# 25 of 44 feed-forward feature pairs by a seven-product scheme, with weight sums on GpSimd and token sums on VectorE

## What was changed

Eleven of the 22 pairs in the second part and fourteen in the first (from pair 8 in the first, from pair 11 in the second) are made by the Strassen-Winograd scheme. The product of one pair is cut in two in each direction: outputs into `a` and `b`, inputs into two halves of four blocks, tokens into two halves of 384. A pair takes two steps of 768 tokens. A step makes seven products of four matmuls of 128x384 each (28 matmuls), where the plain form of the same work has eight. The sums of weight blocks are made by GpSimd once per pair (four operations of 128x512 in bf16, `ssum`, one of them in place in the weight tile), one pair ahead. The sums of token blocks are made by VectorE once per part (`tsum`, eight operations of 128x1536). The results are put together partly in the PSUM banks, by letting products add up there, and partly on ScalarE (three copies out of PSUM) and VectorE (three additions), with the SiLU (two halves) and the multiplications (two halves) as before. The last of the seven products (`P4`) of a step is made in the middle of the next step. Three loads of modulation rows in the first part are issued after the last pair instead of among the pairs, as their buffers hold sums till then.

```diff
+FIRST7 = {0: 8, 2: 11}
+def steps7(L):
+    return 2 * (NJ - FIRST7[L])
+def group7(L, n):
+    return FIRST7[L] + n // 2, n % 2
...
     for j in range(8):
         on("hid", 0, j, 2)
-    for j in range(8, NJ):
-        for t in range(3):
-            on("hid", 0, j, t)
-        if j % 2 == 0 and j <= 18:
+        on("tsum", 0, j // 4, j % 4)
+        if j >= 6:
+            on("ssum", 0, j + 2)
+    for n in range(steps7(0)):
+        on("seven", 0, n)
+        j, p = group7(0, n)
+        if p and j % 2 == 0 and j <= 18:
             on("ada", j // 2 - 1)
+    on("last7", 0)
...
+    for i, j in enumerate([4 + i for i in range(7)] + [0, 1, 2, 3]):
         on("hid", 2, j, 2)
-    for j in range(11, NJ):
-        for t in range(3):
-            on("hid", 2, j, t)
+        if i >= 3:
+            on("tsum", 2, (i - 3) // 4, (i - 3) % 4)
+        if i >= 9:
+            on("ssum", 2, i + 2)
+    for n in range(steps7(2)):
+        on("seven", 2, n)
+    on("last7", 2)
...
+        spare = [xn[:].rearrange("p a d -> p (a d)"), t1[:].bitcast(BF16), RA[:].bitcast(BF16), RB[:].bitcast(BF16), SS[0][:].bitcast(BF16), U[:, 33792:35840]]
+        junk32, Sf32 = junk[:].bitcast(F32), Sfbf[:].bitcast(F32)
+        t384 = tmp3[:].rearrange("p a e -> p (a e)").rearrange("p (a e) -> p a e", e=384)
+        held7 = {"r1": [t384[:, 0, :], t384[:, 1, :]], "r2": [t384[:, 2, :], t384[:, 3, :]], "r5": [junk32[:, 0:384], Sf32[:, 0:384]]}
+        def tsum_(p, i):
+            if i == 3:
+                return hT[:, 0:4, 768 * p + 384:768 * p + 768]
+            return spare[3 * p + i][:, 0:1536].rearrange("p (k t) -> p k t", t=384)
+        def ssum_(j, i):
+            return spare[3 * (j % 2) + i][:, 1536:2048].rearrange("p (k n) -> p k n", n=128)
...
+            def product(bank, before, left, right, ready, start, *names):
+                for k in range(4):
+                    for x in m.need("pe", *before, *ready):
+                        pe.wait_ge(*x)
+                    mm(ps[:, bank, 0:384], left(k), right(k), start and k == 0, k == 3, *(names if k == 3 else []), again=not start)
+            def half4(L, n, row, col):
+                w = W(("w1", L, group7(L, n)[0]))
+                return lambda k: w[:, (4 * col + k) * 256 + row * 128:(4 * col + k) * 256 + row * 128 + 128]
+            def tok4(L, n, row, col):
+                o_ = 768 * group7(L, n)[1] + 384 * col
+                return lambda k: hT[:, 4 * row + k, o_:o_ + 384]
+            def p4(L, n):
+                j, p = group7(L, n)
+                right = tsum_(p, 2)
+                done = [slots.free(("w1", L, j))] if p else []
+                product(n % 3, (), half4(L, n, 1, 1), lambda k: right[:, k, :], [("c22", L, n), ("tsum", L, p, 2)], False, ("P4", L, n), *done)
+            def seven(L, n):
+                j, p = group7(L, n)
+                name = ("w1", L, j)
+                S1, S2, S4 = (ssum_(j, i) for i in range(3))
+                T1, T2, T3 = tsum_(p, 0), tsum_(p, 1), tsum_(p, 3)
+                bx, before = banks.give(n % 3, 1, ("X", L, n), ("hlo", L, n))
+                product(bx, before, half4(L, n, 0, 0), tok4(L, n, 0, 0), [("w", name)], True, ("P1", L, n))
+                bz, before = banks.give(5 + n % 2, 1, ("Z", L, n), ("c11", L, n))
+                product(bz, before, half4(L, n, 0, 1), tok4(L, n, 1, 0), [], True, ("P2", L, n))
+                by, before = banks.give(3 + n % 2, 1, ("Y", L, n), ("c12", L, n))
+                product(by, before, lambda k: S1[:, k, :], lambda k: T1[:, k, :], [("ssum", L, j, 0), ("tsum", L, p, 0)], True, ("P5", L, n))
+                product(bx, (), lambda k: S2[:, k, :], lambda k: T2[:, k, :], [("ssum", L, j, 1), ("tsum", L, p, 1), ("r1", L, n)], False, ("P6", L, n))
+                if n:
+                    p4(L, n - 1)
+                product(by, (), lambda k: S4[:, k, :], tok4(L, n, 1, 1), [("ssum", L, j, 3), ("r5", L, n)], False, ("P3", L, n))
+                product(bx, (), half4(L, n, 1, 0), lambda k: T3[:, k, :], [("ssum", L, j, 2), ("tsum", L, p, 3), ("r2", L, n)], False, ("P7", L, n))
+            def last7(L):
+                b, before = banks.give(6, 2, ("y_ps", L, 0), ("y_read", L, 0))
+                for kk in range(4):
+                    for half in range(2):
+                        y_mm(L, 0, kk, half, b, before, False)
+                p4(L, steps7(L) - 1)
+                for kk in range(4, NJ):
+                    for half in range(2):
+                        y_mm(L, 0, kk, half, b, before, False)
+                banks.i = 2
...
+            def s12(L, n):
+                for w in m.need("act", ("c12", L, n)):
+                    a.wait_ge(*w)
+                r2 = held7["r2"][n % 2]
+                a.activation(out=r2, in_=r2, func=AF.Silu).then_inc(*m.up("act_tile", ("s12", L, n)))
+            def seven(L, n):
+                plain = [("hid", L, 7 if L == 0 else 3, 2), junk_by[0]] if n < 2 else []
+                x, y_ = ps[:, banks.at(("X", L, n)), 0:384], ps[:, banks.at(("Y", L, n)), 0:384]
+                for w in m.need("act", ("P1", L, n), *plain, *([("hlo", L, n - 2)] if n >= 2 else [])):
+                    a.wait_ge(*w)
+                a.activation(out=held7["r1"][n % 2], in_=x, func=AF.Copy).then_inc(*m.up("act_tile", ("r1", L, n)))
+                if n:
+                    s12(L, n - 1)
+                for w in m.need("act", ("P5", L, n), *([("hhi", L, n - 2)] if n >= 2 else [])):
+                    a.wait_ge(*w)
+                a.activation(out=held7["r5"][n % 2], in_=y_, func=AF.Copy).then_inc(*m.up("act_tile", ("r5", L, n)))
+                for w in m.need("act", ("P6", L, n)):
+                    a.wait_ge(*w)
+                a.activation(out=held7["r2"][n % 2], in_=x, func=AF.Copy).then_inc(*m.up("act_tile", ("r2", L, n)))
+                for w in m.need("act", ("c11", L, n)):
+                    a.wait_ge(*w)
+                r1 = held7["r1"][n % 2]
+                a.activation(out=r1, in_=r1, func=AF.Silu).then_inc(*m.up("act_tile", ("s11", L, n)))
+            def last7(L):
+                s12(L, steps7(L) - 1)
+                junk_by[0] = ("hhi", L, steps7(L) - 1)
...
+            def tsum(L, p, i):
+                lo, hi = slice(768 * p, 768 * p + 384), slice(768 * p + 384, 768 * p + 768)
+                free = [("b_ps", L, 7 if L == 0 else 3, 2) if p else ("b_ps", L, 7 if L == 0 else 10, 1)] if i == 3 else [("pre_ssq", L, 11), ("T_ps", L, 11)]
+                if L == 2:
+                    free += [("st_s", 21), ("Sfbf", 11), ("Sf", 11)]
+                for w in m.need("dve", *[("hT", L, c_) for c_ in range(6 * p, 6 * p + 6)], ("xn", L, 11), *free, *([("tsum", L, p, i - 1)] if i else [])):
+                    v.wait_ge(*w)
+                first, second = ((hT[:, 0:4, hi], hT[:, 0:4, lo]), (hT[:, 4:8, hi], tsum_(p, 0)), (hT[:, 4:8, lo], tsum_(p, 1)), (hT[:, 4:8, hi], hT[:, 0:4, hi]))[i]
+                v.tensor_tensor(out=tsum_(p, i), in0=first, in1=second, op=ALU.subtract).then_inc(*m.up("dve_tile", ("tsum", L, p, i)))
+            def c22(L, n):
+                r5 = held7["r5"][n % 2]
+                for w in m.need("dve", ("P7", L, n), ("r5", L, n)):
+                    v.wait_ge(*w)
+                v.tensor_tensor(out=r5, in0=r5, in1=ps[:, banks.at(("X", L, n)), 0:384], op=ALU.add).then_inc(*m.up("dve_tile", ("c22", L, n)))
+            def mults(L, n):
+                j, p = group7(L, n)
+                for w in m.need("dve", ("s12", L, n), ("c22", L, n)):
+                    v.wait_ge(*w)
+                v.tensor_tensor(out=hidden[:, j, 768 * p + 384:768 * p + 768], in0=held7["r2"][n % 2], in1=held7["r5"][n % 2], op=ALU.mult).then_inc(*m.up("dve_tile", ("hhi", L, n)))
+                for w in m.need("dve", ("P4", L, n), ("s11", L, n)):
+                    v.wait_ge(*w)
+                v.tensor_tensor(out=hidden[:, j, 768 * p:768 * p + 384], in0=held7["r1"][n % 2], in1=ps[:, banks.at(("X", L, n)), 0:384], op=ALU.mult).then_inc(*m.up("dve_tile", ("hlo", L, n)))
+            def seven(L, n):
+                if n:
+                    c22(L, n - 1)
+                r1, r2 = held7["r1"][n % 2], held7["r2"][n % 2]
+                for w in m.need("dve", ("P2", L, n), ("r1", L, n)):
+                    v.wait_ge(*w)
+                v.tensor_tensor(out=r1, in0=r1, in1=ps[:, banks.at(("Z", L, n)), 0:384], op=ALU.add).then_inc(*m.up("dve_tile", ("c11", L, n)))
+                if n:
+                    mults(L, n - 1)
+                for w in m.need("dve", ("P3", L, n), ("r2", L, n)):
+                    v.wait_ge(*w)
+                v.tensor_tensor(out=r2, in0=r2, in1=ps[:, banks.at(("Y", L, n)), 0:384], op=ALU.add).then_inc(*m.up("dve_tile", ("c12", L, n)))
+            def last7(L):
+                c22(L, steps7(L) - 1)
+                mults(L, steps7(L) - 1)
+                t1_by[0] = ("hlo", L, steps7(L) - 1)
...
+            def ssum(L, j):
```

(68 more changed lines are left out.)

## What the kernel has to compute

```python
D_MODEL = 1024
D_FF = ((8 * D_MODEL // 3 + 127) // 128) * 128          # 2816 = 22 blocks of 128

def _swiglu(h, w1, w2):
    a, b = jnp.split(h @ w1, 2, axis=-1)
    return (jax.nn.silu(a) * b) @ w2

def _layer(x, mod, ...):
    hh = _rms(x, g_norm[0]) * (1 + mo(1)) + mo(0)
    x = x + 0.5 * mo(2) * _rms(_swiglu(hh, w_ffn1_in, w_ffn1_out), g_norm[1])
    ...
    hh = _rms(x, g_norm[4]) * (1 + mo(7)) + mo(6)
    x = x + 0.5 * mo(8) * _rms(_swiglu(hh, w_ffn2_in, w_ffn2_out), g_norm[5])
```

## Baseline

| what | before |
|---|---|
| time, median of three | 1308.8 us |
| time of the slowest core in the profiled execution (span) | 1306.1 us |
| spans of the eight cores | 1299.1 to 1306.1 us |
| mean granted TensorE clock, by core | 0.973 to 0.980 |
| TensorE busy | 1216.9 us (93%), 6321 matmuls |
| VectorE busy | 563.4 us (43%) |
| ScalarE busy | 363.0 us (28%) |
| GpSimd busy | 227.5 us (17%) |
| share of the ending chain on TensorE | 80% |

### One profiled run, no edit

How to read it: one execution, slowest core, us unless ns; L and a number is a source line. 1 busy time by engine, 2 the same in 40 slices (tenths; PEclk the granted TensorE clock), 3 DMA queues, 4 the chain that set the end, 5 groups by cost and what they waited for, 6 DMA issues and landing times.

```text
span 1306.1 us, 17670 instructions; the slowest of 8 cores (1299.1 to 1306.1 us)
## 1 busy us (share of the span) xinstructions
PE 1216.9 (93%) x6321; PEld 578.9 (44%) x6321; DVE 563.4 (43%) x865; ACT 363.0 (28%) x545; POOL 227.5 (17%) x395
## 2 busy tenths in 40 slices
PE   5399999999999889988999997898999999999997
PEld 2244444444444435544444443453444444444443
DVE  3535122221453878946633386456545221212222
ACT  3333111111232435642211254253123211111111
POOL 2400111110112213322000143232112010000000
PEclk9599999999999989998999998999999999999999
DMA  8990799998228873244445359756995482231332
GB/s 151 220 201 20 125 172 171 165 144 186 98 97 180 188 169 76 65 81 82 80 71 91 71 188 184 154 102 121 167 188 121 97 143 49 49 52 46 128 113 96
DMA packets 44987, 160.17 MB, mean 123 GB/s; under 512 B 5779, under 2 KB 5979, under 8 KB 44894
## 3 DMA queue, kind: packets, MB, share of 16 engines
q0 software_dynamic: 27312, 97.66, 45.5%
q1 hardware_dynamic: 15862, 55.10, 14.0%
q10 hardware_dynamic: 1728, 6.29, 1.2%
HBM read 231.44 MB, written 25.24 MB: 197 GB/s over the span
## 4 chain that ended last, share of the span: by engine, by line
PE 80%; DVE 7%; DMA 4%; ACT 3%; issue 3%; POOL 2%; DVEq 0%; ACTq 0%; POOLq 0%; SPq 0%
PE ps L498 79%; DMA sb_U<-x_in 2%; DMA sb_W<-w_all 2%; PE ps L580 1%; DVE sb_Sb L1075 1%; DVE sb_bn L1112 1%; DVE sb_bn L1142 1%; ACT sb_xn L860 1%; DVE sb_U L1103 0%; DVE sb_t L995 0%; POOL sb_rst L1232 0%; ACT sb_Sfbf L852 0%; ACT sb_U L838 0%; DVE sb_Sa L1075 0%; DVE sb_U L1128 0%
## 5 line engine op out<-in xcount | busy, mean ns | idle before, releaser
L498 PE MATMUL ps<-sb_hT,sb_W 128*128 128x512 bf16 x2688 | 598.2, 381 | 6.7 <-ACT sb_hT L795 5.5
L498 PEld LDWEIGHTS ps<-sb_hT,sb_W 128*128 128x128 bf16 x2688 | 261.9, 98 | 319.0 <-issue 15.5
L498 PE MATMUL ps<-sb_W,sb_U 128*128 128x512 bf16 (+1 forms) x1312 | 286.4, 380 | 15.7 <-DMA sb_W<-w_all 14.5
L1034 DVE TENSOR_TENSOR sb_U<-sb_tmp,ps 128x512 bf16<-128x512 f32 x132 | 90.6, 687 | 321.0 <-PE ps L498 300.5
L498 PEld LDWEIGHTS ps<-sb_W,sb_U 128*128 128x128 bf16 x1312 | 130.1, 100 | 165.9 <-issue 18.3
L1221 POOL DMA_DIRECT2D sb_W<-w_all x186 | 100.4, 549 | 586.7 <-PE ps L498 563.7
L498 PE MATMUL ps<-sb_W,sb_hT 128*128 128x512 bf16 x768 | 178.2, 389 | 13.3 <-DVE sb_Sb L1075 5.1
L816 ACT ACTIVATE sb_tmp<-ps 128x512 f32<-128x512 f32 x132 | 78.9, 598 | 328.5 <-PE ps L498 320.6
L498 PEld LDWEIGHTS ps<-sb_W,sb_hT 128*128 128x128 bf16 x768 | 75.4, 100 | 104.1 <-issue 23.3
L1020 DVE SCALAR_TENSOR_TENSOR sb_t<-ps,sb_rst,sb_RG 128x1024 f32<-128x1024 f32 x35 | 44.9, 1284 | 147.5 <-POOL sb_rst L1232 146.8
L809 ACT ACTIVATE sb_junk<-ps 128x1024 bf16<-128x1024 f32 x35 | 35.8, 1024 | 197.0 <-PE ps L498 197.0
(11 more groups left out here) (134 smaller groups left out, 741.7 us busy)
## 6 DMA issues: line engine op xcount, KB each, us to landing
sb_W<-w_all POOLq DMA_DIRECT2D x186, 512.0 KB, 12.8
xs<-sb_xb SPq DMA_DIRECT2D x24, 512.0 KB, 2.9
sb_xb<-xs SPq DMA_DIRECT2D x24, 512.0 KB, 4.3
sb_U<-x_in SPq DMA_DIRECT2D x12, 512.0 KB, 23.0
sb_xb<-x_in SPq DMA_DIRECT2D x12, 512.0 KB, 5.2
y_out<-sb_xb SPq DMA_DIRECT2D x11, 512.0 KB, 2.9
sb_RG<-rows_s SPq DMA_DIRECT2D x7, 512.0 KB, 8.2
st_out<-sb_Sb ACTq DMA_DIRECT2D x6, 512.0 KB, 8.3
```

The lines of the kernel that those rows point to most:

```text
L498: ins = pe.matmul(out, lhsT=lhsT, rhs=rhs, start=start, stop=stop)
L1034: v.tensor_tensor(out=hidden[:, j, t * 512:(t + 1) * 512], in0=tmp3[:, i, :], in1=ps[:, banks.at(("b_ps", L, j, t)), :], op=ALU.mult).then ...
```

## Expected

TensorE was taken to bound the kernel where the change acts: 25 pairs at 1.27 us less give 32 us, less 3 to 4 us for starts, waits and row loads leaves 28 to 29 us, so 1280 us, range 1273 to 1292 us.

## Measured

Faster: a run takes 1.1% less time than it did.

The changed kernel stands at a ratio of 0.9887 to the one before (95% interval 0.9865 to 0.9909), which is 1294.0 us against 1308.8 us, a gain of 14.8 us. Two of its four runs were disturbed and are left out, so that the ratio rests on two, 1292.7 and 1296.3 us. Every time of a changed kernel in this text is its ratio times 1308.8 us, and the interval of a ratio is worth 2.3 to 2.9 us on either side.

A forecast was written before the change was run, and what follows sets the result against it.

The forecast's parts named there:

- The saving of a pair: Both feed-forward parts: 56 matmuls of 384 columns replace 48 of 512, so a pair takes 8.96 us, 1.27 us less.
- The engines beside TensorE: Per 4.48 us step, VectorE gets 2.6 us and ScalarE 2.4 us; GpSimd keeps some 2.7 us of room per first-part pair.
- GpSimd waited for TensorE to free slots, so loads run ahead of use: First part: DMA rings at a share of 1.04, but GpSimd waited 131.5 of 167 us, so loads run ahead.
- the later row loads, the starts and short waits together: Taken off the saving: 3 to 4 us for starts of two stretches, short waits between dependent products and later row loads.
- the sums as GpSimd's busy time: GpSimd, per pair of 8.96 us: four weight sums of 1.15 us, 4.6 us, beside the weight issues of 0.54 us each.
- the count of columns: TensorE, 25 pairs: 384-column matmuls at three quarters of 0.213 us, 0.160 us each, give 32 us less.
- The way to a slower kernel that the forecast named: GpSimd's sums slow from 1.15 to about 2.6 us, pair 11 us, end near 1328 us; chance of slower by over 0.2% 0.05.

## Review

### Why the prediction was half right

**Main cause.** The time saved in the first feed-forward part was given back at its end, where TensorE waited for weight tiles. They came late for two reasons of about equal weight: GpSimd issued their loads behind its weight sums, and three row loads and the rope table went to the DMA rings while the last of them were in flight. With both put right the kernel took 1282.8 us instead of 1294.0 us. On core 7 the pairs ended 15.6 us earlier, and the second output block of that part began 0.4 us later than before. Of these 16.0 us, 0.65 us are the last product, which is made after the last pair, and 10.7 us are TensorE's waits for the last four of the eleven output weight tiles. The rest is 4.7 us, of which some 4 us can be counted as low clock: two groups of four matmuls took 1.87 us each instead of 1.02 us, and the 84 matmuls after the last wait took 20.63 us, where 18.3 us is their time at a granted clock of 1.00. With the scheme in the second part alone (11 pairs of 25) the kernel took 1294.1 us, and with all 25 pairs 1294.0 us, each known to some 2.5 us. On the cores other than the slowest the first part did keep something, up to 5 us.

**The saving of a pair: right.** The forecast was 10.2 us down to 8.96 us, 1.27 us less. The 10.2 us came from 33 us divided by the 155 matmuls that touch them, which is a little short: GpSimd's weight issues, which follow the pairs, stand 10.36 us apart before. After, in the stretch of equal steps, four matmuls of 384 columns start every 0.65 us (292.27 after 291.62 us, for instance), 0.1625 us each, so that 56 take 9.10 us: 1.26 us less. The page "TensorE: Matmul & The Clock Gate" of the Trainium skill, section "Back-to-back issue gap", gives N / 2.4 + 2.5 ns, 162.5 ns for 384 columns, as the gap of an isolated matmul, and about 131 ns at 512 columns for a stream of weight loads and matmuls. The trace agrees with the first, but in such a stream: 10.36 us for 48 matmuls of 512 columns are 216 ns each, not 131 ns. Eleven pairs give 13.9 us, less 1.2 us of waiting in the first step, and the kernel with the second part alone gained 14.7 us (12.4 to 17.0 by its interval).

**The engines beside TensorE: right as to their busy time.** The forecast was that the added work of VectorE, ScalarE and GpSimd fits into the time of the products, and it did. In 33 us of the second part's pairs GpSimd was busy 18.69 us and VectorE 20.71 us, with TensorE at 33.00 us. Within the scheme TensorE waited for them only once in each part, 1.2 us in its first step.

**The step that failed: "GpSimd waited for TensorE to free slots, so loads run ahead of use".** The forecast took GpSimd's 131.5 us of waiting as a sign that the DMA rings, at a share of 1.04, would not hold TensorE up. That wait tells that GpSimd's program was not behind; it does not tell how far ahead of use a load lands. Before, no core waited for a weight tile at the end of the first part; after, all eight did, 7.8 to 12.2 us. The DMA share of 1.04 in the stretch from 196 to 229 us of the kernel before was the number to take seriously. The rings carried 163 GB/s over 131 to 320 us before and 164 GB/s after: they were close behind TensorE in the first part. In the kernel before they went idle only about 10 us after the last pair (on core 5 a share of 0.88 from 310 to 320 us and 0.13 from 320 to 330 us, with the last pair over at 309.11 us). A saving of 16 us on TensorE used up that cover, with the loads in the order that they had. The page "DMA: Bandwidth & Descriptors" of the Trainium skill, section "Issuing engines are not separate DMA queues", says that transfers started by different engines run on the same 16 DMA engines and interleave; the runs agree, since with SyncE's loads alone held back TensorE could use the last of GpSimd's weight tiles from 308.34 us instead of 314.55 us on one core.

**Two choices of the change made it worse, and both were in the diff.** The three row loads were moved from among the pairs to the point right after the last pair, where they and the rope table (2.25 MB) take ring time while the last output tiles are in flight. The forecast took off 3 to 4 us for the later row loads, the starts and short waits together. With rows and rope table held back until the last output tile had landed, and nothing else changed, the kernel took 5.9 us less (1288.1 us). How that divides between the rows, which the change had moved, and the table, which it had not, was not tested. And GpSimd, which issues the weight loads in order, now first waits for a product and makes 5 us of sums, so that even loads whose slots were already free stood behind them. The forecast had costed the sums as GpSimd's busy time, 4.6 us out of 8.96, and not as a delay of everything issued after them. With the issues put ahead of the sums the kernel took 1288.5 us; with both edits 1282.8 us. That is a gain of 26 us, where the forecast had 28 to 29 us; so the count of columns was sound, and the two orders account for 11 of the 14 us missed. It also shows that the rate of the rings by itself cost at most a few microseconds here; most of the loss was in what was issued when.

**The low clock: not in the forecast.** While TensorE waited, the granted clock fell from 1.00 to 0.50, the 1.2 GHz level, and was back at 1.00 only in the stretch from 320 us on. Changed kernel, core 7, in slices of 5 us:

```profile
295.00:300.00 5.00, 4.84 (x24) 1.99 (x21) 0.47 (x1) 0.00 (x0) 0.53 (x1) 1.00 1.00 221
300.00:305.00 5.00, 2.18 (x6) 0.44 (x4) 0.00 (x0) 0.00 (x0) 0.00 (x0) 0.73 1.02 218
305.00:310.00 5.00, 1.25 (x4) 0.44 (x4) 0.00 (x0) 0.00 (x0) 0.00 (x0) 0.50 0.99 164
310.00:315.00 5.00, 1.07 (x4) 0.20 (x3) 0.00 (x0) 0.00 (x0) 0.00 (x0) 0.50 1.03 244
315.00:320.00 5.00, 5.00 (x15) 1.87 (x14) 0.97 (x1) 1.11 (x2) 0.78 (x2) 0.57 0.48 168
320.00:325.00 5.00, 5.00 (x25) 2.27 (x24) 1.54 (x2) 0.00 (x0) 0.00 (x0) 1.00 0.26 105
```

In the last two of these TensorE was never idle. It made 15 matmuls at a mean clock of 0.57 and 25 at 1.00, the full 2.4 GHz level.

**The way to a slower kernel that the forecast named, GpSimd's sums slowed down to 2.6 us each, did not come.** By kind the sums took 1.15 to 1.5 us in the mean, and the longest single one 1.87 us.

What the runs leave open is the rest of some 2 to 3 us between 1282.8 us and the forecast; it was not taken apart. With both orders put right, waits of 0.5 to 3.7 us for weight tiles remained, the 3.7 us on the core that was the slowest of that execution.

### What to carry to other kernels

Before TensorE's work in a stretch is cut, look at the DMA share of the same stretch: where it is near 1.0, the rings can be the next limit, and the saving ends when the cover they had is used up, here at the place where eleven weight tiles are needed in a short time. Compare the bytes up to that place with the time that will be left, not the issuing engine's idle time. An engine that issues loads in order delays all of them by whatever work is put ahead. Put the issues first, and keep loads that are not urgent off the rings until the urgent ones have landed.

### What the hardware showed that was not expected

GpSimd's sums and those operations of VectorE that read both inputs from SBUF lengthen each other. The multiplication of two SBUF tiles (128x384) took 0.55 us where it ran alone and 0.89 us beside a sum, and that sum took 1.47 instead of 1.15 us:

```profile
271.64 0.89 DVE L1170 TENSOR_TENSOR sb_U<-sb_tmp,sb_junk 128x384 bf16<-128x384 f32 x1
...
276.19 0.55 DVE L1170 TENSOR_TENSOR sb_U<-sb_tmp,sb_Sfbf 128x384 bf16<-128x384 f32 x1
```

The sum of 1.47 us began at 272.06 us, within the first of these two. A token sum of 128x1536 in bf16 took 2.30 us beside GpSimd's sums and 0.95 us without them. VectorE's 128x384 additions that read PSUM stayed at 0.55 us. The page "GPSIMD Engine Reference" of the Trainium skill, section "Key points", names this contention for VectorE's instructions with two SBUF inputs; the trace agrees. In the stretches of pairs it cost nothing, as TensorE was busy for all of them and neither engine was the limit.
